# Order of the own-token products in a hybrid attention and HGRN2 layer on eight cores: two at a time in the gates' stage, and behind the key transposes in the keys' stage

**Profile.** One profiled execution on the slowest core, in us unless ns is written; L12 is line 12 of the kernel. 1 busy time (PEld: TensorE's weight loads), 2 busy tenths in 40 slices (PEclk: granted clock), 3 DMA queues, 4 the chain that ended last, 5 costly groups with the idle time before them and its releaser, 6 DMA issues.

```text
span 451.9 us, 7525 instructions; the slowest of 8 cores (447.0 to 451.9 us)
## 1 busy us (share of the span) xinstructions
PE 412.0 (91%) x2740; PEld 312.4 (69%) x2740; DVE 215.3 (48%) x443; ACT 151.8 (34%) x278; POOL 70.6 (16%) x89
## 2 busy tenths in 40 slices
PE   0668699999999999999779999998999899999997
PEld 0555477367777676778668988986777677787654
DVE  0455448834844775665245655527575851000022
ACT  3643324324212621222243425123763563110120
POOL 0201100000000010010066776223600000100010
PEclk9986999999999999999997999999999999999999
DMA  7999962598445461913505530222004158974494
GB/s 199 324 328 333 330 228 94 167 314 267 144 150 171 139 188 33 291 49 112 168 2 186 163 119 10 86 94 94 0 1 133 56 187 261 312 289 166 125 307 171
DMA packets 12803, 76.73 MB, mean 170 GB/s; under 512 B 1376, under 2 KB 2016, under 8 KB 5088
## 3 DMA queue, kind: packets, MB, share of 16 engines
q1 hardware_dynamic: 12768, 76.27, 52.2%
HBM read 76.00 MB, written 0.26 MB: 169 GB/s over the span
## 4 chain that ended last, share of the span: by engine, by line
PE 78%; DVE 6%; DMA 5%; issue 4%; ACT 4%; POOL 2%; SPq 0%; DVEq 0%; ACTq 0%; POOLq 0%
PE PS L496 18%; PE PS L497 16%; PE PS L498 16%; PE PS L503 13%; DMA xt<-tokens 4%; PE PS L842 3%; PE PS L789 2%; DMA wraw<-w_units 2%; PE PS L730 1%; PE PS L744 1%; PE PS L821 1%; DVE wgate L1299 1%; PE PS L555 1%; PE PS L657 1%; PE PS L634 1%
## 5 line engine op out<-in xcount | busy, mean ns | idle before, releaser
L496 PE MATMUL PS<-hT,wgate 128*128 128x512 f32 (+1 forms) x192 | 72.1, 376 | 6.7 <-DVE wgate L1299 6.6
L498 PE MATMUL PS<-hT,wgate 128*128 128x512 f32 (+1 forms) x192 | 69.4, 361 | 0.0
L497 PE MATMUL PS<-hT,wgate 128*128 128x512 f32 (+1 forms) x192 | 69.3, 361 | 0.0
L496 PE MATMUL PS<-wkey,hT 128*128 128x256 f32 x192 | 56.5, 294 | 0.0
L497 PE MATMUL PS<-wkey,hT 128*128 128x256 f32 x192 | 55.2, 288 | 0.0
L498 PE MATMUL PS<-wkey,hT 128*128 128x256 f32 x192 | 55.1, 287 | 0.0
L496 PEld LDWEIGHTS PS<-hT,wgate 128*128 128x128 f32 x192 | 36.8, 191 | 20.0 <-issue 15.1
L498 PEld LDWEIGHTS PS<-hT,wgate 128*128 128x128 f32 x192 | 37.0, 193 | 5.6
L497 PEld LDWEIGHTS PS<-hT,wgate 128*128 128x128 f32 x192 | 37.0, 193 | 5.4 <-issue 0.5
L496 PEld LDWEIGHTS PS<-wkey,hT 128*128 128x128 f32 x192 | 37.7, 196 | 2.5 <-issue 2.0
L497 PEld LDWEIGHTS PS<-wkey,hT 128*128 128x128 f32 x192 | 37.8, 197 | 0.0
(11 more groups left out here) (240 smaller groups left out, 731.7 us busy)
## 6 DMA issues: line engine op xcount, KB each, us to landing
wraw<-w_units SPq DMA_DIRECT2D x32, 1024.0 KB, 9.7
wraw_side<-w_units SPq DMA_DIRECT2D x14, 1024.0 KB, 9.7
wraw_summed<-w_units SPq DMA_DIRECT2D x4, 1024.0 KB, 14.3
wraw<-w_f SPq DMA_DIRECT2D x7, 512.0 KB, 11.4
xt<-tokens SPq DMA_DIRECT2D x3, 1024.0 KB, 10.2
wraw_more<-w_units SPq DMA_DIRECT2D x3, 1024.0 KB, 13.5
wraw_top<-w_units SPq DMA_DIRECT2D x3, 1024.0 KB, 15.5
wraw<-w_b SPq DMA_DIRECT2D x4, 512.0 KB, 8.3
```

The source lines that it names most:

```text
L496: mm(dst, xh, yh, start=first, stop=False)
L497: mm(dst, xh, yl, start=False, stop=False)
L498: return mm(dst, xl, yh, start=False, stop=last)
```

**Timings so far.**

| what | before |
|---|---|
| device time, median of 3 runs | 453.39 us |
| profiled execution, its own time | 453.49 us |
| its span, slowest core (core 4) | 451.9 us |
| spans of the 8 cores | 447.0 to 451.9 us |
| TensorE busy (matmul) | 412.0 us, 91% |
| VectorE busy | 215.3 us, 48% |
| ScalarE busy | 151.8 us, 34% |
| GpSimd busy | 70.6 us, 16% |
| mean DMA rate | 170 GB/s |

**Reference program.**

```python
h = _rms(x, norm_gain) * (1.0 + scale) + shift
o_a = _diff_attention(q_l, concatenate([k_c, k_l]), concatenate([v_c, v_l]), lam)
q_h = silu(h @ W["hgrn_q"]);  f_l, b_l = _log_forget(h @ W["f_fwd"]), _log_forget(h @ W["f_bwd"])
o_h, _ = _hgrn2_bidir(q_h, f_l, b_l, v_hl, ...)
ya = _rms(o_a) * (1.0 - lam_init) * silu(h @ W["attn_z"])
yh = _rms(o_h) * silu(h @ W["hgrn_z"])
g_a, g_h = split(sigmoid(h @ W["merge_gate"]))
x = x + gate * ((g_a * (ya @ w_ba) + g_h * (yh @ w_bh)) @ w_o)
```

**Change tried.**

`first_steps` places the own units at other steps. Nothing is added or removed, and no instruction changes. For even heads the two units of the head stand together behind f and ahead of the scan scores, where one was ahead of them and one behind the transposes. For odd heads they stand together behind b, where one was behind f and one behind b. In the keys' stage the units at blocks 3, 5, 7, 9 and 11 stand behind the key transposes, so ahead of the within-block products, where they stood ahead of the transposes.

```diff
     for h in range(2, HEADS):
         steps.append(("f", h))
-        products(1)
         if h % 2 == 0:
+            products(2)
             steps.append(("scan", h // 2 - 1))
         if h == 3:
             steps.append(("turn", "q"))
         steps.append(("b", h))
         if h % 2 == 0:
             steps.append(("at", h // 2 - 1))
-        products(1)
+        else:
+            products(2)
...
-        if i % 2 == 1:
+        if i == 1:
             products(1)
         if i >= 2:
             steps.append(("kT", i - 2))
+        if i % 2 == 1 and i > 1:
+            products(1)
```

**Outcome.** The kernel needs nearly the same time, 0.44% less.

The changed kernel takes 451.62 us, the median of 6 runs (450.64 to 452.01). The kernel before takes 453.52 us over 6 runs on the same chip. The ratio is 0.9956, with a 95% interval of 0.9941 to 0.9971: 2.0 us faster, where 2.1 was forecast. Runs in which the cores of one die were slowed on the whole are left out of every comparison, and of some experiments one run or none is left.

A forecast was written before the change was run, and what follows sets the result against it. TensorE's own stream was taken to set the time. Terms -2.5 (tile sizes), -1.7 (last scan), +0.8, +1.1 and +0.2 (new load waits) gave -2.1 us: 451.3 us, range 450.6 to 452.4 (0.53).

The forecast's parts named there:

- Tile sizes, 2.5 us: TensorE, heads and keys' stage: 18 fewer changes of tile size take 2.5 us off its work, 0.14 each.
- an odd key block: Keys' stage, blocks 3, 5 and 7: each 0.27 us shorter with the unit behind the key transposes.
- The rival that they give nothing back: Changes of tile size save nothing: +0.4 us, 453.8, no change to be measured; chance 0.12.
- The last scan, 2.8 to 1.1: TensorE's wait for decayed queries behind b7 falls from 2.8 to about 1.1 us by one more unit of cover, gain 1.7.
- q's fourth unit, 0.8: Ahead of scan 0, the unit is wanted before its load lands: a new TensorE wait of 0.8 us.
- Scan 1, 1.1: Behind b3, f5's load waits for zH's first unit and its split delays the decays: a new wait of 1.1 us.
- Scan 2, 0.2: Behind b5, the same chain through f7's load and zA's first unit, with more cover: a new wait of 0.2 us.
- the late gate load: Rival: f5's and f7's 0.5 MB loads take 6.4 us, scans 1 and 2 wait 3.6 and 2.7: 456.3 us, slower; chance 0.13.
- The wait at the first key transposes: TensorE's wait of 2.3 us there, from the last scan transposes through GpSimd, stays.
- Block 11, nothing: Keys' stage: the sigmoid comes about 0.4 us later, hidden by TensorE's 1.9 wait for VectorE's copy of hT: costs nothing.

The follow-up runs named there:

- experiment 7: Kernel before, own units untouched, with the second key unit's split moved from step b7 to the step of gA's second unit: 447.51 us, ratio 0.9885.
- experiment 2: Changed kernel with the second key unit's split moved from step b7 to the step of gA's second unit: 446.3 to 448.1 us, ratio 0.9885.
- Experiment 1: Changed kernel with gA's first own unit put back between f7 and b7: ratio 0.9998 to the kernel before.
- 8: Changed kernel with gA's fourth unit at key block 2 instead of 3, ahead of the first key transposes: 447.42 us, ratio 0.9889.
- experiment 10: Changed kernel with the splits of the second key unit, f5 and f7 late, gA's fourth unit left at block 3: ratio 0.9835.
- experiment 9: Changed kernel with the second key unit, f5 and f7 split late and gA's fourth unit ahead of the first key transposes: 442.64 us, ratio 0.977.
- experiments 3 and 11: Changed kernel with f5's and f7's splits moved to zH's and zA's second units, run twice: only one run left, 450.42 us, ratio 0.995.

**Why the prediction was right, and the step that missed.**

**Tile sizes, 2.5 us: right.** The account gives 2.5 to 2.7 between the kernels before and after, experiments 7 and 2 give 2.6 to 2.8 on cores without a fall of the clock, and an odd key block is 0.31 shorter against 0.27. The rival that they give nothing back falls. The 2.6 over 18 changes is 0.14 for each, which includes the dearer first matmul behind the border. The Trainium skill ("TensorE: Matmul & The Clock Gate", Step-by-step: what each phase is for) puts a drain at about 128 cycles; by that estimate 18 of them are 1.0 us, and the traces show more.

**The last scan, 2.8 to 1.1: missed.** The step said: "That chain hangs on b7's end alone." It doesn't, and this is the step that failed. The chain contains ScalarE's split of the second key unit, whose high part takes the place of a raw buffer that gA's first own unit uses. That unit was ahead of b7 and is behind it now; it starts at the end of b7 and is 1.8 us long. ScalarE waits 1.01 for it, the chain is 1.1 us longer, and of the 1.74 us of new cover only 0.6 shorten TensorE's wait, which is 2.2. Experiment 1 takes the unit away and the wait on ScalarE goes; experiment 2 moves the split and the wait on TensorE goes. What the unit covers it had itself made longer. The release was in the code (`split_hi` asks for the last user of the buffer that it writes over); I read the trace of before, where that wait was long over and left no row.

**q's fourth unit, 0.8:** measured 0.53 on the slowest core, 0 to 0.8 over all. **Scan 1, 1.1:** 1.53 on the slowest core, 0.8 to 1.5 over all, since the load took 3.4 to 4.2 us where 3.9 was assumed. **Scan 2, 0.2:** 0.43, 0.3, and 0 on six cores. The Trainium skill ("DMA: Bandwidth & Descriptors", Anatomy of one DMA) gives its fit for loads issued by GpSimd, and these are SyncE's; the estimate by it, 3.2 us for 0.5 MB, lies just below the shortest of them, and the 3.9 from the trace was nearer. The load didn't take as long as 1 MB, so the late gate load didn't decide. In other executions with this order of loads it took up to 5.3 us (experiments 2 and 8), so the rival was nearer than this trace tells. The wait at the first key transposes stayed at 2.31, as forecast. **Block 11, nothing:** the sigmoid's wait rose by 0.59 and the next fell by 0.4, which leaves 0.2.

**Why the total came out all the same: luck.** With the measured terms the slowest core has -2.6 - 0.6 + 0.5 + 1.5 + 0.4 + 0.2 = -0.6, where the forecast had -2.1. Between the two profiled executions the slowest core's span fell by 1.5 us. The clock has no part in this, as both slowest cores (4 before, 5 after) have 0.88 behind the key transposes. The rest is the place of the slowest core: it reached the unit behind f2 at 96.10 before and at 95.27 after, 0.8 earlier ahead of anything that was changed. This spread among the cores (93.6 to 96.8 before, 94.1 to 96.5 after) is no effect of the change. Over all eight cores the waits are 1.1 us longer on average, which makes -1.5. There the clock adds: before, five cores had a second fall or a longer one, after only two, at 1.6 us each, which is 0.6 on average, and the spans fell by 2.5 us on average (449.5 to 447.1). The clock isn't in my sum at all. So the forecast of -2.1 against -2.0 is closer than its terms: the last scan was 1.1 too favourable, scans 1 and 2 together 0.7 and block 11 0.2, against 0.3 the other way at q's fourth unit, and things that the forecast didn't have made up for it.

**What to carry to other kernels.**

Before counting new work as cover for a chain, look through the chain for what it waits on in the code, not in the trace alone: a release that was long over leaves no row, and the moved work may be just what it waits for. A split that nothing needs yet doesn't belong in front of a chain on which TensorE waits: moving one such step brought 5.2 us here, and moving eleven own units 2.0. Price a wait with the clock behind it: read the granted clock behind each wait, on every core.

**What was unexpected of the hardware.**

**A wait can cost more than its length, and the length doesn't tell how much.** A wait of 2.8 us taken away brought 5.2 us (experiment 7, 4.3 to 6.1). On core 1, whose clock fell once before and not at all in 7, the stretch of the account went from 213.5 to 209.3 us, 2.8 of it by the wait and 1.4 by the clock. A wait of 2.2 taken away brought 3.2, and one of 2.3 cut to 0.5 brought 3.0, but there the intervals hold the wait alone too. The level is 0.50, which is 1.2 of 2.4 GHz.

No rule comes out of the table. In experiments 2 and 7 the wait at the first key transposes was the same 2.3 us as before, and the clock fell behind it on three cores and on one instead of eight; the wait some 20 us ahead of it was gone. But in experiment 10 that wait is gone too, and the clock fell on all eight, while experiment 9, which differs only in the unit that fills the 2.3 us, has no fall. And behind the last scan the same 2.2 us came with no fall in the changed kernel, and with six and eight in experiments 3 and 11, where the waits ahead of it were the ones taken away. What decides stays open; no run here separates the work ahead of the wait from the moment at which it falls.

**The price of a change of tile size** on the array is 0.14 us on average in this kernel, for passing between 128x128 and 128x64 products. Eighteen of them are 2.6 us.
